# Mixture of experts in units of 32 slots on four column groups, with the gated rows added to the residual in DRAM by the scatter

### What is the reference?

```python
def moe(h, w_router, b_router, w1, b1, w2, b2):
    logits = (ht @ w_router + b_router).astype(jnp.float32)
    top_vals, top_idx = lax.top_k(logits, TOP_K)
    gates = jax.nn.softmax(top_vals, axis=-1)
...
    def expert_block(args):
        tok, gate, e = args
        xb = h_pad[tok]
        z = xb @ w1[e] + b1[e]                      # w1[e]: 1024 x 2048, 8 MB
        y = clamped_swiglu(z) @ w2[e] + b2[e]       # w2[e]: 1024 x 1024, 4 MB
        return y * gate[:, None].astype(y.dtype)
...
    out = jnp.zeros((T + 1, D), y_slots.dtype).at[slot_tok].add(y_slots.reshape(P, D))
...
        y = moe(h, w_router[l], b_router[l], w1[l], b1[l], w2[l], b2[l])
        x = x + gt_f[:, None, :] * y
```

### What does the change do?

Blocks of 64 slots become units of 32, at least two for each expert. The up product goes on four column groups (one for each quarter of the 2048 columns), the down product on four as well (two halves of the columns, two halves of the sum over the rows of w2, which are added afterwards by ScalarE and VectorE). The up product of a unit stands ahead of the down product of the unit before it, across experts too. The second bias is a product with three bf16 parts, as the first was. VectorE multiplies each row with the gate of its slot and with the modulation's gate, and the scatter adds it to the residual, which now lies in `acc_dram`; a copy inside DRAM to `out` ends the kernel. The gate of each slot is made by a second set of products with one-hot rows ahead of the first unit. Loads of w1 take two k rows with all 2048 columns (8 KB in one run) and no longer one quarter of the columns (2 KB in one run).

```diff
-SLOTS = 64
+SLOTS = 32
+QUART = D // 4
 HALF = D // 2
-MAXBLK = 64
+UNITS = 128
+MAXUNITS = 122
+NTHR = 14
...
-    x1_dram = nc.dram_tensor("x1_dram", (S, D), F32).ap()
-    h2_dram = nc.dram_tensor("h2_dram", (2 * S, HALF), F32).ap()
-    y_dram = nc.dram_tensor("y_dram", (2 * NA, HALF), F32).ap()
+    acc_dram = nc.dram_tensor("acc_dram", (2 * S + 2 * SLOTS, HALF), F32).ap()
+    h2_dram = nc.dram_tensor("h2_dram", (4 * S, QUART), F32).ap()
...
             def load_w1(e, b, n):
-                sp.dma_start(w1b[b][:, 8 * n:8 * n + 8, :], w1_v[:, e, :, 512 * n:512 * n + 512])\
-                    .then_inc(in_w[b][(n % 2) * 2 + n // 2], 16)
-
-            def load_w2(e, b, part, half):
-                k0 = half * 4 + part * 2
-                sp.dma_start(w2b[b][:, k0:k0 + 2, :], w2_v[:, e, k0:k0 + 2, :])\
-                    .then_inc(in_w[b][4 + part * 2 + half], 16)
+                sp.dma_start(w1b[b][:, 2 * n:2 * n + 2, :], w1_v[:, e, 2 * n:2 * n + 2, :]).then_inc(in_w[b][n], 16)
+
+            def load_w2(e, b, n):
+                sp.dma_start(w2b[b][:, 2 * n:2 * n + 2, :], w2_v[:, e, 2 * n:2 * n + 2, :]).then_inc(in_w[b][4 + n], 16)
...
+            sp.wait_ge(h2_tr, NT)
+            load_w1(1, 1, 1)
+            sp.wait_ge(rank_mm, 1)
+            load_w1(1, 1, 3)
+            sp.wait_ge(blkg_mm, 1)
             load_w1(1, 1, 2)
...
+                    for n in range(4):
+                        sp.wait_ge(up_mm[n], last)
+                        underway(n)
                         load_w1(e, b, n)
-                    for j, (used, part) in enumerate(((down_half, 0), (down_half, 0), (down_mm, 1), (down_mm, 1))):
-                        sp.wait_ge(used, last)
-                        underway(4 + j)
-                        load_w2(e, b, part, j % 2)
-            before_last = sp.value_load(table[0:1, NE - 1:NE], min_val=NE - 1, max_val=MAXBLK)
-            sp.wait_ge(down_mm, before_last)
-            sp.dma_start(k3(x1r, D), x1_dram.rearrange("(t p) d -> p t d", p=P)).then_inc(in_x1r, 16)
-            sp.dma_start(b2, A["b2"].rearrange("l e n -> (l e) n")).then_inc(in_b2, 16)
+                    for n in range(4):
+                        sp.wait_ge(down_mm[n], last)
+                        underway(4 + n)
+                        load_w2(e, b, n)
             sp.wait_ge(moe_done, 1)
-            for i in range(2 * NT):
-                sp.dma_start(yall[:, i], y_dram.rearrange("(t p k h) d -> p t h k d", t=NT, k=TOPK, h=2)[:, i // 2, i % 2])\
-                    .then_inc(in_y[i], 16)
-            for i in range(2 * NT):
-                sp.wait_ge(acc_ok, i + 1)
-                sp.dma_start(out_v[:, i // 2, (i % 2) * HALF:(i % 2 + 1) * HALF], acc[:, i * HALF:(i + 1) * HALF])\
-                    .then_inc(out_done, 16)
-            sp.wait_ge(out_done, 16 * 2 * NT)
+            sp.dma_start(out.rearrange("b (p r) d -> p (b r d)", p=P),
+                         acc_dram[0:2 * S, :].rearrange("(p r) d -> p (r d)", p=P)).then_inc(out_done, 16)
+            sp.wait_ge(out_done, 16)
...
+            def slot_gates(js):
+                for j in js:
+                    pe.wait_ge(blkg_ok, j + 1)
+                    last = pe.matmul(bank[4][0:2 * SLOTS, 0:UNITS], slothot[:, j, 0:2 * SLOTS], blkhot[:, j, :],
+                                     start=(j == 0), stop=(j == NT * TOPK - 1))
+                return last
...
+            def up(b, buf, nth, before):
+                w1, ready = w1b[buf], in_w[buf]
                 pe.wait_ge(xT_ok, b + 1)
-                pe.wait_ge(pick_ok, b + 1)
-                for part in range(2):
-                    for half in range(2):
-                        pe.wait_ge(ready[2 * part + half], 16 * nth)
-                        n = 2 * half + part
-                        o = bank[part][64 * half:64 * half + 64, :]
-                        pe.matmul(o, pick[:, :], b1s[:, 512 * n:512 * n + 512], start=True, stop=False)
-                    for k in range(KD):
-                        for half in range(2):
-                            n = 2 * half + part
-                            last = pe.matmul(bank[part][64 * half:64 * half + 64, :],
-                                             xgT[:, k % 4, (k // 4) * 64:(k // 4) * 64 + 64], w1[:, 8 * n + k, :],
-                                             start=False, stop=(k == KD - 1))
-                    last.then_inc(up_mm[part], 1)
-
-                pe.wait_ge(act_ok, 2 * b + 1)
+                pe.wait_ge(pick1_ok, b + 1)
+                pe.wait_ge(lin_ok, b + 1)
+                for n in range(4):
+                    pe.matmul(bank[0][32 * n:32 * n + 32, :], pick1, b1s[:, 512 * n:512 * n + 512], start=True, stop=False)
+                for c in range(4):
+                    pe.wait_ge(ready[c], 16 * nth)
+                    for k in range(2 * c, 2 * c + 2):
+                        for n in range(4):
+                            last = pe.matmul(bank[0][32 * n:32 * n + 32, :], xgT[:, k % 2, (k // 2) * 32:(k // 2) * 32 + 32],
+                                             w1[:, k, 512 * n:512 * n + 512], start=False, stop=(k == KD - 1))
+                    last.then_inc(up_mm[c], 1)
+                    if c == 2 and before:
+                        turn_act(b)
+
+            def turn_act(b):
+                pe.wait_ge(act_ok, b)
                 for c in range(2):
                     last = pe.transpose(bank[3][:, c * P:(c + 1) * P], act_[:, c * P:(c + 1) * P], ident)
                 last.then_inc(act_tr, 1)
-                turn_rows(b + 1)
-                for part in range(2):
-                    pe.wait_ge(actT_ok, 2 * b + 1 + part)
-                    for fh in range(2):
-                        pe.wait_ge(ready[4 + 2 * part + fh], 16 * nth)
-                        for c in range(2 * part, 2 * part + 2):
-                            if part == 0 and fh == 1 and c == 1:
-                                pe.wait_ge(act_ok, 2 * b + 2)
-                                for a in range(2, 4):
-                                    last = pe.transpose(bank[3][:, a * P:(a + 1) * P], act_[:, a * P:(a + 1) * P], ident)
-                                last.then_inc(act_tr, 1)
-                            for half in range(2):
-                                last = pe.matmul(bank[4][64 * half:64 * half + 64, :],
-                                                 actT[:, c, 64 * fh:64 * fh + 64],
-                                                 w2[:, 4 * fh + c, 512 * half:512 * half + 512],
-                                                 start=(part == 0 and fh == 0 and c == 0),
-                                                 stop=(part == 1 and fh == 1 and c == 3))
-                    last.then_inc(down_mm if part else down_half, 1)
+
+            def down(b, buf, nth):
+                w2, ready = w2b[buf], in_w[buf]
+                pe.wait_ge(pick2_ok, b)
+                pe.wait_ge(y_ok, b)
+                for half in range(2):
+                    pe.matmul(bank[4][32 * half:32 * half + 32, :], pick2, b2s[:, 512 * half:512 * half + 512],
+                              start=True, stop=False)
+                pe.wait_ge(actT_ok, b)
+                for n in range(4):
+                    pe.wait_ge(ready[4 + n], 16 * nth)
+                    for i in range(2):
+                        for half in range(2):
+                            r = 64 * i + 32 * half
+                            last = pe.matmul(bank[4][r:r + 32, :], actT[:, i, 32 * n:32 * n + 32],
+                                             w2[:, 2 * n + i, 512 * half:512 * half + 512],
+                                             start=(n == 0 and i == 1), stop=(n == 3))
+                    last.then_inc(down_mm[n], 1)
...
+            slot_gates(range(NT * TOPK)).then_inc(blkg_mm, 1)
+            turn_rows(0)
+            up(0, 0, 1, False)
+            turn_rows(1)
+
+            def bounds(e):
+                first = pe.value_load(table[0:1, bass.ds(e, 1)], min_val=0, max_val=MAXUNITS - 2)
+                end = pe.value_load(table[0:1, bass.ds(e + 1, 1)], min_val=2, max_val=MAXUNITS)
+                return first, end
+
+            def expert(e, buf, nth):
+                first, end = bounds(e)
+                with pe.Fori(first + 1, end) as b:
+                    up(b, buf, nth, True)
+                    turn_rows(b + 1)
+                    down(b, buf, nth)
+                return end
+
+            with pe.Fori(0, PAIRS - 1) as i:
+                end = expert(2 * i, 0, i + 1)
+                up(end, 1, i + 1, True)
+                turn_rows(end + 1)
+                down(end, 0, i + 1)
+                end = expert(2 * i + 1, 1, i + 1)
+                up(end, 0, i + 2, True)
+                turn_rows(end + 1)
+                down(end, 1, i + 1)
+            end = expert(NE - 2, 0, PAIRS)
+            up(end, 1, PAIRS, True)
+            turn_rows(end + 1)
+            down(end, 0, PAIRS)
```

(168 more changed lines are left out.)

318 lines of the change are left out of this document (133 added, 185 removed).

### What did one profiled run look like?

One profiled execution on the slowest core, in us unless ns is written; L12 is line 12 of the kernel. 1 busy time (PEld: TensorE's weight loads), 2 busy tenths in 40 slices (PEclk: granted clock), 3 DMA queues, 4 the chain that ended last, 5 costly groups with the idle time before them and its releaser, 6 DMA issues.

```text
span 1577.3 us, 17701 instructions
## 1 busy us (share of the span) xinstructions
PE 1452.0 (92%) x6313; PEld 593.1 (38%) x6314; DVE 317.0 (20%) x802; ACT 277.4 (18%) x479; POOL 158.5 (10%) x275
## 2 busy tenths in 40 slices
PE   5999989897899998799999999999988889999896
PEld 2444436445433333333333333333334333333332
DVE  2110015235311111011111111111110111111016
ACT  2261126511111111011111111101100101111010
POOL 0000030030111011001110111111100010110100
PEclk9999989997799999899999999999998999999998
DMA  9905740135479999999983999999999995899967
GB/s 385 376 1 213 256 160 4 50 151 220 160 280 397 386 394 394 394 397 346 396 325 134 394 394 397 396 395 394 392 394 392 393 392 226 304 395 393 394 252 269
DMA packets 194702, 488.37 MB, mean 310 GB/s; under 512 B 8774, under 2 KB 9478, under 8 KB 191386
## 3 DMA queue, kind: packets, MB, share of 16 engines
q1 hardware_dynamic: 186768, 467.19, 78.4%
q0 software_dynamic: 7440, 20.72, 3.5%
q10 hardware_dynamic: 474, 0.19, 0.1%
HBM read 473.37 MB, written 20.46 MB: 313 GB/s over the span
## 4 chain that ended last, share of the span: by engine, by line
PE 59%; DMA 34%; DVE 3%; ACT 2%; issue 1%; POOL 1%; SPq 0%; POOLq 0%; DVEq 0%; ACTq 0%
PE bank L709 24%; DMA WA<-w 16%; DMA WB<-w 15%; PE bank L730 12%; PE bank L519 7%; PE bank L631 3%; DMA WB<-w_in 2%; PE bank L552 2%; PE bank L603 1%; PE bank L479 1%; POOL WB L1194 1%; PE bank L592 1%; PE bank L705 1%; PE bank L692 1%; PE bank L727 1%
## 5 line engine op out<-in xcount | busy, mean ns | idle before, releaser
L709 PE MATMUL bank<-WA,WORK 128*64 128x512 f32 x1536 | 354.5, 613 | 0.0
L709 PE MATMUL bank<-WB,WORK 128*64 128x512 f32 x1408 | 318.7, 603 | 0.0
L709 PEld LDWEIGHTS bank<-WA,WORK 128*64 128x64 f32 x1536 | 133.5, 141 | 199.0 <-issue 176.5
L709 PEld LDWEIGHTS bank<-WB,WORK 128*64 128x64 f32 x1408 | 119.2, 139 | 179.7 <-issue 159.1
L730 PE MATMUL bank<-WA,WORK 128*64 128x512 f32 x768 | 175.4, 598 | 0.9
L1144 DVE TENSOR_SCALAR WORK<-bank 128x256 f32<-128x256 f32 x92 | 39.1, 425 | 626.6 <-PE bank L709 626.6
L730 PE MATMUL bank<-WB,WORK 128*64 128x512 f32 x704 | 160.8, 598 | 0.8
L892 ACT ACTIVATE WORK<-WORK 128x256 f32<-128x256 f32 x92 | 37.9, 412 | 514.2 <-DVE WORK L1144 514.2
L894 ACT ACTIVATE WORK<-bank 128x256 f32<-128x256 f32 x92 | 35.3, 383 | 445.3 <-PE bank L716 339.4
L519 PE MATMUL bank<-WB 128*128 128x512 f32 x256 | 111.4, 592 | 1.7 <-DMA WB<-w_in 1.7
L705 PE MATMUL bank<-WORK 96*64 96x512 bf16 x184 | 44.3, 394 | 54.1 <-DMA WA<-w 31.9
(11 more groups left out here) (217 smaller groups left out, 912.9 us busy)
## 6 DMA issues: line engine op xcount, KB each, us to landing
WA<-w SPq DMA_DIRECT2D x64, 2048.0 KB, 14.4
WB<-w SPq DMA_DIRECT2D x64, 2048.0 KB, 14.5
WA<-w SPq DMA_DIRECT2D x64, 1024.0 KB, 8.6
WB<-w SPq DMA_DIRECT2D x64, 1024.0 KB, 9.2
WA<-w_ada SPq DMA_DIRECT2D x12, 2048.0 KB, 19.6
WA<-y_dram SPq DMA_DIRECT2D x8, 1024.0 KB, 12.7
WB<-w_in SPq DMA_DIRECT2D x1, 4096.0 KB, 36.4
WB<-w_in SPq DMA_DIRECT2D x2, 2048.0 KB, 32.6
```

The lines of the kernel that those rows point to most:

```text
L709: last = pe.matmul(bank[part][64 * half:64 * half + 64, :], xgT[:, k % 4, (k // 4) * 64:(k // 4) * 64 + 64], w1[:, 8 * n + k, :], start=Fa ...
```

### How fast was the old version?

| What | Value |
|---|---|
| Time, median of 3 runs | 1579.59 us (1579.26 to 1580.93) |
| Span of the profiled execution | 1577.3 us |
| TensorE busy (PE) | 1452.0 us, 92% |
| VectorE, ScalarE, GpSimd busy | 317.0, 277.4, 158.5 us |
| Chain that ended last | PE 59%, DMA 34%, DVE 3% |
| Bytes moved | 488.37 MB, mean 310 GB/s, up to 398 GB/s in a stretch |
| DMA engines' time for the weight queue (q1) | 78.4% of 16 engines' span |
| Gather of a block's rows, issue to landing | 6.2 us, x47 |
| Scatter of a block's rows, issue to landing | 6.0 us, x46 |
| Indirect DMA instruction on GpSimd | 1033 ns (scatter), 1054 ns (gather) |

### Did it help?

The edit saved 1.1% of the run time.

The changed kernel takes 1561.65 us (median of 4 runs, 1559.12 to 1565.80), beside 1580.26 us for the kernel before in the same comparison: a ratio of 0.9891 with an interval of 0.9867 to 0.9914, or 18.6 us faster. The forecast was 1530 us, some 50 us faster. The profiled execution has a span of 1560.4 us.

A forecast was written before the change was run, and what follows sets the result against it. The prediction took TensorE and the weight stream to bound the kernel in turns. Its terms, 35 + 5 + 13 - 4, gave about 49 us saved, so 1530 us, from 1492 to 1566; faster with 0.86.

The forecast's parts named there:

- 35 of standstill: Weight stream in the stage of the blocks: of 77 us in which it stood still behind TensorE, about 35 us removed.
- 5 at the last expert: Last expert of the stage: 5 us more saved, beside the 35 us of standstill.
- The number of units: Rounding of slots: 46 blocks become some 83 units and not 92, about 95 us less work for TensorE.
- The time of a unit: TensorE in one unit: about 6.9 us up, 3.5 down, with transposes and biases 11.4 us, half of a block.
- The end: From the first load of expert rows: 35.5 us become a DRAM copy of 15 to 20 us plus longer scatter, 13 saved.
- The weight stream: Stretches where the stream is the limit, 32.7 us for each expert: the change is worth nothing there.
- The start: Routing ahead of the first unit: sixteen gate columns and their products lose 6 us, part hidden, counted as 4.
- The strongest way to the other side: Gathers and adding scatters sharing a queue: a unit takes 13.5 us, 83 units 1120 against 1040 us, time about 1620 us.

### Why was the prediction wrong?

The direction was right and the time of 1561.65 us lay in the range, but the gain was 18.6 us and not 50. For the stage of the blocks the sum had 40 us less (35 of standstill, 5 at the last expert); from its first to its last product the stage took 7.9 us more, 1130.7 for 1122.8. That the time still lay in the range is in part luck: a faster weight stream and a shorter end, neither priced at what it gave, made up for that. Point by point:

- **The number of units, the step that failed.** The prediction said that 46 blocks of 64 slots would become some 83 units of 32. They became 90. It gave no working for the 83, and did not ask how many experts have more than one block. By the router of the reference only nine have more than 64 tokens (70, 102, 110, 119, 123, 126, 180, 220, 230), and of these only 70 and 220 leave the last block at most half full. The other 23 experts have one block each and get two units for it, since two is the least in this kernel, even the twelve with at most 32 tokens. 83 would have needed a saved unit in all nine. The scatter's count of 90 in the profile agrees. (With one unit allowed for these twelve the same counts give 78; no run tried that.) With seven units taken away (126 of 2048 assignments left out) the kernel took 1510.2 us, 51.5 less; with two units for each block, 92 in all, it took 1579.4 us, and its ratio to the kernel before was 0.9983. So a unit is worth 7 to 9 us, the two that the finer slots saved gave 15 to 18 us, and the seven that I counted on and that were not there are 50 us. With 83 units the gain would have been 70.9 us, so the other terms of the sum were some 20 us too small together.
- **The time of a unit.** I said 11.4 us. The float32 products came out as said, at 0.43 us for four instructions (48 in 5.15 us), and 16 of them took 1.92 us, as in the early products of the kernel before. The 0.43 did not follow from that row, though, which gives 0.48 for four. A unit took 11.72 us, against half of 22.62, 11.31, for half a block. Its up and down products are 24 groups of four instructions, which at 0.43 us are 10.3 us; the rest is 1.4 us in each unit, 2.8 for 64 slots, where a block had 2.0. A second bias is new in it: without its products the unit took 11.53 us. In the chain of waits a unit has two pairs of transposes at 0.37 us each, the first bias at 0.22 and the second at 0.32; for 64 slots that is 1.5 us of transposes and 1.1 of biases, where the block had 1.2 and 0.4. 90 x 11.72 = 1055 us against 46 x 22.62 = 1040 us: TensorE got no relief, and of the 35 us of standstill of the weight stream that I wanted to see removed nothing was. The longest standstill went from 39.5 to 48.3 us, and all together from 81 to 108. Nor were there 5 us saved at the last expert: from the last issue of its weights to the last product it is 36.1 us, where it was 26.4.
- **The rest of the gain, by sum.** The stretches in which TensorE has no gap grew by 41.4 us, to 668.3. Two things that I had undersized or not seen at all paid for that.
- **The end.** I expected 13 us; it was 24.5. From the last product to the end it had been 40.2 us (8 MB read back, summed, stored) and it became 15.7. The copy of 2 MB inside DRAM took 8.3 us from issue to landing and not 15 to 20, a range for which the forecast named no row. The timeline of the changed kernel behind its last product:

```profile
1544.68 0.59 ACT L894 ACTIVATE WORK<-bank 64x512 f32<-64x512 f32 x1 [5.32 <-PE bank L731]
...
1547.72 1.41 POOL L1255 DMA_INDIRECT acc_dram<-WORK,scur  x1 [2.21 <-DVE WORK L1174]
1551.47 0.19 POOL L1323 TENSOR_TENSOR gcur<-gcur 128x1 int32<-128x1 int32 x1 [2.34 <-DMA acc_dram<-WORK,scur]
1551.69 0.55 SPq L451 DMA_DIRECT2D out<-acc_dram  x1
```

- **The weight stream.** I said that where it limits the change is worth nothing. These stretches became 33.5 us shorter. By an estimate from their lengths and rates some 18 us of that are pace (402 to 409 GB/s, where it had been 387 to 394), and the rest are bytes that now flow while TensorE limits. The pace comes mainly from w1 in runs of 8 KB and not of 2 KB: with runs of 2 KB put back (and four DMAs for each one) the changed kernel took 1608.7 us, 1.9% more than the kernel before. So without the layout of the load, to which the forecast gave nothing, there is no win: it is worth 47 us in the changed kernel, where a slower stream limits 792 us in place of 462. The Trainium skill, page "DMA: Bandwidth & Descriptors", section "Why small descriptors are slow (HBM only)", names a fixed overhead of about 3 cycles for each packet beside one cycle for each 32 bytes; an estimate from that page is 67 cycles for 64 useful ones at 2 KB and 259 for 256 at 8 KB, 3.5% apart, and 2.3% for the whole stream, as w2, a third of the bytes, keeps its runs of 4 KB. The measured step, 388 to 390 against 406 to 410 GB/s with the engines about equally busy, is 5%: the same direction, twice the size.
- **The start.** I had 6 us lost ahead of the first unit and counted 4. The first product came at 414.0 us and not later than before (414.3). What is lost comes one unit later: the first up product ends at about 421.3, and the second begins at 424.3, since its rows were gathered only from 414.6 on.
- **The strongest way to the other side** was that gathers and adding scatters hold a unit. They don't: units follow each other at 11.72 us without a gap where the weights are there, and took 11.53 without the second bias. But the adds are not free. With a scatter that overwrites, the kernel took 1553.5 us, 8.2 less, and the weight stream ran at 415 to 416 GB/s.
- **The order of the products**, on which the prediction said nothing, matters more than all of these. With the down product right behind its own up product, and nothing else reordered, the changed kernel took 1906.7 us: TensorE waits in each unit for the activation (1.43 us) and for the addition and gating of the unit before (1.85 us more), the granted clock behind these waits is 0.68, so that the down product takes 5.39 us and not 3.81, and a unit takes 16.7 us.

The main cause of the outcome: the finer slots took away only 2 of 92 units, so TensorE's work, at 1055 against 1040 us, did not shrink, and what made the kernel 18.6 us faster is the shorter end (24.5 us) and the shorter stretches of the weight stream (33.5 us) less the longer stretches of TensorE (41.4 us). The prices of single changes don't add up to that, since each depends on the others: without the two saved units almost nothing of the gain is left, without the runs of 8 KB it turns into a loss. How the 41.4 us divide between the cost of a unit, the faster stream, which reaches TensorE's limit more often, and the later release of the w2 buffers was not tried. After a standstill the first w2 load now follows the first w1 load after 18.9 us (870.35 to 889.23), where it was 13.9 (854.01 to 867.88).

### What carries over to other kernels?

Count the units that the data give before pricing a finer grain: a mean fill says little when two of nine experts decide. Where a stream and an engine take turns as the limit, sum the stretches by their limit, and price the runs of each DMA in the stretches of the stream; here that was worth more than the tiling. And a finer tile pays every fixed cost once more for each tile, so compare what is not product time for the same number of slots (2.8 against 2.0 us for 64).

### What did the runs show of the hardware?

- Short runs and adding scatters each slow the weight stream, at a full share of the DMA engines (1.02 to 1.05), in windows of 40 us in one stretch of the stage: w1 in 2 KB runs without adds 392 to 394 GB/s (the kernel before), 2 KB with adds and four times the DMAs 384 to 390, 8 KB with adds 406 to 410, 8 KB without adds 415 to 416. The runs of w2 are 4 KB in all.
- Four column groups of 32 run float32 products side by side, over a long stretch as well: 48 instructions took 5.15 us, four in 0.43 us, the time that two of 64 columns took in the kernel before (32 in 6.87 us), at a granted clock of 1.00 (2.4 GHz) over 400.6 us.
- The clock fell behind short waits: with 3.3 us of waits in each unit of 16.7 us the next 5.4 us had a mean granted clock of 0.68, and the whole run 0.92 in place of 0.97.
- Transposes over all 128 columns between products of 32 columns: the weight load for them follows 0.84 us of idle weight loading, where it is 0.30 within the products; a pair of them holds 0.37 us of the chain. Whether they cost more than their own time is not shown. The Trainium skill, page "TensorEngine Tiling (Array Packing)", section "Key Properties", says that a change of the tiling mode drains TensorE. The idle 0.84 us fits that, but the kernel before has 0.81 us there between products of 64 columns, and no run took the transposes away.
- The adding scatter takes GpSimd 1459 ns for each issue, the same scatter without the add 929 ns.
